# Attention of a fused diffusion step: probabilities signalled and turned in parts, value products in another order of banks, finer waits for banks

## The chip, the cores and the metric

One core of a Trainium2 chip. The metric is the device time of one execution in microseconds (us); of several runs the median counts. All tensors are float32.

## The reference, cut to what matters

The step is one trunk layer: adaLN modulation, a mixer (latent attention beside a long convolution, both gated), layer norm, an expert-choice feed-forward with 16 experts, and a second layer norm. It runs on 128 context tokens and 256 latent tokens. The change touches only the attention:

```
kv    = (kv_all @ w_ukv).reshape(keys, 8, 128 + 128)
s     = einsum('qhd,khd->hqk', q_nope, k_nope) + einsum('qhr,kr->hqk', q_rope, k_rope)
p     = softmax(s * 192 ** -0.5)
attn  = einsum('hqk,khd->qhd', p, v)
```

There are 8 heads. Context tokens attend to the 128 context keys. Latent tokens attend to 384 keys: 128 cached ones and their own 256. The latents' rotary queries are turned by a 2-D rotation before the scores.

## The kernel before, in words

The program is written by hand, engine by engine, with semaphores. TensorE (PE), VectorE (DVE), ScalarE (ACT), GpSimd (POOL) and SyncE (SP) each have one list of instructions in a fixed order. SP streams all large weights through a ring of 6 slots of 2 MB and refills a slot when the engine that used it signals. POOL issues small loads. Order of the work: conditioning and filter spectra, query and key-value projections, **attention**, the projections of the convolution branch (L1190) with modulation sums on DVE, the convolution (`hyena`), the gates (`gates`, L780 and L795), the output product and routing (L810 to L875), the 16 experts (L989, L1024), the last norms.

PSUM has eight banks `ps[0]` to `ps[7]` of 128x512. Attention takes these steps, in the function `attention` of the PE block (L604 to L696) and its counterparts on DVE (L1592 to L1624) and ACT (L1263 to L1305):

- **Rotation.** PE multiplies the four packs of rotary queries by a permutation into banks 0 to 3 (L611). DVE reads each bank, multiplies and adds (L1595 to L1597), and signals `rot_done` per pack.
- **Turned keys.** Meanwhile PE transposes the key-value latents and the rotary keys into banks 4, 5 and 6 (L615, L617). ACT copies them out (L1265, L1266) and signals `kvT_done` three times.
- **Value products.** PE waits for `kvT_done` 3, `rot_done` 4 and `rq_done` 1 (L620 to L622). Then it makes eight products of 128x512, number m into bank m, each from two halves of the latents (L629). ACT copies bank after bank (L1269) and signals `val_done` each time. PE waits for all eight (L632).
- **Heads.** `keys(h)` makes the turned keys of a head in bank 0 (L638), ACT copies them (L1279). `scores(h)` makes three tiles of scores in two banks, 1 and 2 or 3 and 4 (L654, L655). DVE takes the maxima (L1605, L1607), ACT the exponentials and their sums (L1287). DVE inverts the sums (L1615), scales the three tiles of `prob` in place (L1618) and signals `prob_done` once. `turn(h)` transposes seven blocks of 128x128 into banks 5 and 6 (L664, L670). DVE copies them (L1623, L1624), and `attend(h)` multiplies by the values into bank 7 (L679, L681), which ACT copies (L1293).

The order on PE sets how the heads overlap (L685 to L696): in turn h stand `scores(h+1)`, `keys(h+2)`, `turn(h)`, `attend(h-1)`. The last two heads have no keys to make, so `turn(6)` stands straight behind `scores(7)`, and `turn(7)` behind `attend(5)`.
The wait for all eight copies, the one signal of the three scalings, and the wait and order in the turn are:

```
pe.wait_ge(S["val_done"], 8)
...
for tile, c0, c1 in ((0, 0, P), (1, P, 512), (2, 512, 896)):
    ins = dve.tensor_scalar(pr, pr, srr[:, h % 2, tile:tile + 1], None, ALU.mult)
ins.then_inc(S["prob_done"], 1)
...
pe.wait_ge(S["prob_done"], h + 1)
pe.transpose(ps[5][:, 0:P], pr[:, 0:P], ident)
for kb in range(3):
    for tile in range(2):
```

Of the kernel before, what the change touches and what calls it, by code (L numbers as in the profile page):

```python
# [14 lines left out]
ALU = mybir.AluOpType  # L15
ACT = mybir.ActivationFunctionType
# [54 lines left out]
def build(nc, t, consts, outs, mods_dram):  # L71
# [6 lines left out]
    with ExitStack() as ctx:  # L78
# [5 lines left out]
        ps = [ctx.enter_context(nc.psum_tensor(f"ps{i}", [P, 512], F32)) for i in range(8)]  # L84
# [15 lines left out]
        vals = view(A_MG, 4, H * VH)  # L100
# [435 lines left out]
        def _(pe):  # L536
# [67 lines left out]
            def attention(n):  # L604
# [13 lines left out]
                mm.then_inc(S["kvT_ps"], 1)  # L618

                pe.wait_ge(S["kvT_done"], 3)  # L620
                pe.wait_ge(S["rot_done"], 4)
                pe.wait_ge(S["rq_done"], 1)  # L622
                for kb in range(4):
                    for half in range(2):
                        m = 2 * kb + half
                        for k in range(2):
                            rhs = w[:, k, half * 1024:(half + 1) * 1024]\
                                .rearrange("p (h c) -> p h c", c=256)[:, :, NOPE:256]
                            mm = pe.matmul(ps[m][:, :].rearrange("p (h c) -> p h c", c=P),  # L629
                                           kvT[:, k, kb * P:(kb + 1) * P], rhs, start=(k == 0), stop=(k == 1))  # L630
                        mm.then_inc(S["val_ps"], 1)
                pe.wait_ge(S["val_done"], 8)  # L632

                def keys(h):
                    if h >= 1:
                        pe.wait_ge(S["kT_done"], h)
                    for k in range(2):
                        mm = pe.matmul(ps[0][:, :], w[:, k, h * 256:h * 256 + NOPE], kvT[:, k, :],  # L638
                                       start=(k == 0), stop=(k == 1))
                    if h == H - 1:  # L640
                        release(mm, n)
                    else:
                        mm.then_inc(S["kT_ps"], 1)

                def scores(h):
                    pe.wait_ge(S["kT_done"], h + 1)
                    if h >= 2:
                        pe.wait_ge(S["exp_done"], 3 * (h - 1))
                    r0 = 64 * (h % 2)
                    b0, b1 = ps[1 + 2 * (h % 2)], ps[2 + 2 * (h % 2)]  # L650
                    for tile, out, k0, k1 in ((0, b0[:, 0:P], 0, P), (1, b0[:, P:512], P, 512),
                                              (2, b1[:, 0:384], P, 512)):
                        tok = slice(tile * P, (tile + 1) * P)
                        pe.matmul(out, qN[:, h, tok], kT[:, h % 2, k0:k1], start=True, stop=False)  # L654
                        mm = pe.matmul(out, qR[r0:r0 + ROPE, h // 2, tok], krT[r0:r0 + ROPE, k0:k1],  # L655
                                       start=False, stop=True)
                    mm.then_inc(S["sc_ps"], 1)

                def turn(h):
                    pe.wait_ge(S["prob_done"], h + 1)  # L660
                    if h >= 1:
                        pe.wait_ge(S["pT_done"], h)
                    pr = prob[:, h % 2, :]
                    pe.transpose(ps[5][:, 0:P], pr[:, 0:P], ident)  # L664
                    for kb in range(3):
                        for tile in range(2):
                            out = (ps[5][:, P + tile * P:2 * P + tile * P] if kb == 0 else
                                   ps[6][:, (kb - 1) * LS + tile * P:(kb - 1) * LS + (tile + 1) * P])
                            c0 = P + tile * 384 + kb * P
                            mm = pe.transpose(out, pr[:, c0:c0 + P], ident)  # L670
                    mm.then_inc(S["pT_ps"], 1)
# [530 lines left out]
        def _(act):  # L1202
# [63 lines left out]
            act.activation(krT, ps[6][:, :], ACT.Copy).then_inc(S["kvT_done"], 1)  # L1266
            for m in range(8):
                act.wait_ge(S["val_ps"], m + 1)
                act.activation(vals[:, m // 2, (m % 2) * 512:(m % 2 + 1) * 512], ps[m][:, :], ACT.Copy)\  # L1269
                   .then_inc(S["val_done"], 1)  # L1270

            def keys_copy(h):
# [127 lines left out]
        def _(dve):  # L1400
# [210 lines left out]
            for h in range(H):  # L1611
                if h + 1 < H:
                    maxima(h + 1)
                dve.wait_ge(S["exp_done"], 3 * (h + 1))
                link(dve.reciprocal(srr[:, h % 2, :], srs[:, h % 2, :]))  # L1615
                for tile, c0, c1 in ((0, 0, P), (1, P, 512), (2, 512, 896)):
                    pr = prob[:, h % 2, c0:c1]
                    ins = dve.tensor_scalar(pr, pr, srr[:, h % 2, tile:tile + 1], None, ALU.mult)  # L1618
                ins.then_inc(S["prob_done"], 1)
                dve.wait_ge(S["pT_ps"], h + 1)  # L1620
                if h >= 2:
                    dve.wait_ge(S["av_ps"], h - 1)
                dve.tensor_copy(probT[:, h % 2, 0:384], ps[5][:, 0:384])  # L1623
                dve.tensor_copy(probT[:, h % 2, 384:896], ps[6][:, :]).then_inc(S["pT_done"], 1)  # L1624
# [446 lines left out]
```

## Time and profile before

| | us |
|---|---|
| Median of 3 runs | 2279.92 (2279.8, 2279.92, 2284.39) |
| The profiled execution, its own time | 2281.06 |
| Its span, from the first to the last instruction | 2279.3 |
| PE busy in the span | 2146.2 (94%) |
| DVE busy | 785.5 (34%) |
| ACT busy | 133.7 (6%) |

The profiled execution is 1.14 us longer than the median; 1.76 us of its time lie outside its span. Positions below are us from the start of the span. Attention on PE lies between 212.1 and 312.6. In an interval view, the granted clock of TensorE stands as a share of full speed: 1.00 is 2.4 GHz, 0.50 is 1.2 GHz. The end of a matmul in the trace is modelled and reaches past the start of the next one, so the pace of PE is read from starts. "Idle before" is the time in which an engine had nothing running ahead of an instruction, and the name behind it is what released it.

### The profile page before, as it was taken

The numbers are of one execution on the slowest core, as the hardware profiler recorded it, in microseconds if no ns is written. First come the engines' busy times: TensorE is split into PE (matmuls) and PEld (weight loads), VectorE is DVE, ScalarE is ACT, GpSimd is POOL, SyncE is SP. The second block draws the span as 40 slices with busy tenths as digits, with TensorE's granted clock in tenths as the row PEclk, the third lists the DMA queues.
The fourth block names the chain that finished last, engine by engine and source line by source line (L and its number), as shares of the span: only waits on it lengthen the run. The fifth ranks groups of instructions, "written<-read, shape, count | busy, mean of one in ns | idle before, by whom it ended". The sixth has DMA issues, their size and how long they took to land.

```text
span 2279.3 us, 18554 instructions
## 1 busy us (share of the span) xinstructions
PE 2146.2 (94%) x8142; PEld 1033.2 (45%) x8142; DVE 785.5 (34%) x1072; ACT 133.7 (6%) x280; POOL 64.2 (3%) x101
## 2 busy tenths in 40 slices
PE   5999999999999999999999899999999999988886
PEld 2455455556555555555444543333333333322222
DVE  4321365645537668610123512222211222221114
ACT  1111310000000000000000100000000000000000
POOL 1010000010000001000100000000000000000001
PEclk9899999999999999999999899999999999999998
DMA  9983036642256566772798499999999999999993
GB/s 345 375 332 111 0 113 222 210 134 97 100 177 221 213 228 244 258 249 83 284 384 329 167 388 428 427 427 428 428 427 428 429 427 427 428 427 428 428 427 155
DMA packets 159035, 674.22 MB, mean 296 GB/s; under 512 B 8241, under 2 KB 84747, under 8 KB 123561
## 3 DMA queue, kind: packets, MB, share of 16 engines
q1 hardware_dynamic: 152642, 650.02, 72.2%
q0 software_dynamic: 5408, 19.79, 2.3%
q10 hardware_dynamic: 904, 3.22, 0.4%
q8 instruction: 64, 1.05, 0.2%
q14 instruction: 17, 0.14, 0.0%
HBM read 666.48 MB, written 6.52 MB: 295 GB/s over the span
## 4 chain that ended last, share of the span: by engine, by line
PE 68%; DMA 27%; DVE 4%; issue 1%; ACT 0%; ACTq 0%; DVEq 0%
PE ps L780 15%; DMA ring<-in_w_up_dram 13%; DMA ring<-in_w_gate_dram 13%; PE ps L989 9%; PE ps L1190 7%; PE ps L795 7%; PE ps L810 7%; PE ps L710 4%; PE ps L1024 3%; PE ps L587 2%; PE ps L599 1%; PE ps L552 1%; PE ps L1166 1%; PE ps L930 1%; PE ps L655 1%; DMA arena<-in_hy_filt_freq_dram 1%
## 5 line engine op out<-in xcount | busy, mean ns | idle before, releaser
L989 PE MATMUL ps<-ring,arena 128*64 128x512 f32 (+1 forms) x2048 | 468.7, 601 | 36.7 <-DMA ring<-in_w_gate_dram 26.5
L780 PE MATMUL ps<-arena,ring 128*128 128x384 f32 x1024 | 331.9, 486 | 0.0
L989 PEld LDWEIGHTS ps<-ring,arena 128*64 128x64 f32 (+1 forms) x2048 | 140.6, 137 | 354.3 <-issue 258.6
L1433 DVE SCALAR_TENSOR_TENSOR arena<-ring,arena 128x2048 f32<-128x2048 f32 x120 | 282.2, 2352 | 53.6 <-DMA ring<-in_w_ada_dram 48.8
L780 PEld LDWEIGHTS ps<-arena,ring 128*128 128x128 f32 x1024 | 194.3, 190 | 137.5 <-issue 2.6
L1912 DVE TENSOR_TENSOR arena<-ps,arena 128x512 f32<-128x512 f32 x180 | 116.0, 686 | 390.7 <-PE ps L930 390.7
L1024 PE MATMUL ps<-ring,arena 128*64 128x512 f32 x1024 | 226.1, 595 | 11.1 <-DMA ring<-in_w_down_dram 8.6
L810 PE MATMUL ps<-ring,arena 128*128 128x512 f32 x384 | 168.5, 598 | 3.1 <-DVE arena L1727 3.1
L795 PE MATMUL ps<-arena,ring 128*128 128x384 f32 x512 | 166.4, 486 | 0.0
L1190 PE MATMUL ps<-arena,ring 128*128 128x384 f32 x512 | 165.6, 486 | 0.0
L1024 PEld LDWEIGHTS ps<-ring,arena 128*64 128x64 f32 x1024 | 71.1, 137 | 153.4 <-issue 131.2
L1190 PEld LDWEIGHTS ps<-arena,ring 128*128 128x128 f32 x512 | 97.2, 190 | 68.2 <-issue 0.9
L795 PEld LDWEIGHTS ps<-arena,ring 128*128 128x128 f32 x512 | 97.3, 190 | 67.8
L810 PEld LDWEIGHTS ps<-ring,arena 128*128 128x128 f32 x384 | 72.8, 192 | 92.8 <-issue 89.1
L1978 DVE TENSOR_TENSOR arena<-ps,arena 128x512 f32<-128x512 f32 x16 | 11.1, 692 | 263.5 <-PE ps L1024 263.5
L930 PE MATMUL ps<-arena 48*128 48x512 f32 x360 | 101.6, 641 | 0.0
L710 PE MATMUL ps<-arena,ring 128*128 128x384 f32 x256 | 83.7, 486 | 1.1 <-DVEq L1642 1.1
L710 PEld LDWEIGHTS ps<-arena,ring 128*128 128x128 f32 x256 | 48.4, 190 | 34.9 <-DVEq L1642 1.3
L1723 DVE TENSOR_TENSOR arena<-ps,arena 128x384 f32<-128x384 f32 x16 | 8.8, 552 | 152.4 <-PE ps L795 152.3
L930 PEld LDWEIGHTS ps<-arena 48*128 48x128 f32 x360 | 27.1, 184 | 73.1 <-issue 73.1
L1630 DVE SCALAR_TENSOR_TENSOR arena<-ps,arena 128x127 f32<-128x127 f32 (+1 forms) x48 | 17.8, 412 | 100.5 <-ACT arena L1317 56.7
L1756 DVE TENSOR_TENSOR ps<-ps,arena 128x512 f32<-128x512 f32 x12 | 8.4, 700 | 107.4 <-PE ps L810 107.4
(304 smaller groups left out, 1361.2 us busy)
## 6 DMA issues: line engine op xcount, KB each, us to landing
ring<-in_w_gate_dram SPq DMA_DIRECT2D x64, 2048.0 KB, 23.4
ring<-in_w_up_dram SPq DMA_DIRECT2D x64, 2048.0 KB, 24.8
ring<-in_w_down_dram SPq DMA_DIRECT2D x64, 2048.0 KB, 25.6
ring<-in_w_ada_dram SPq DMA_DIRECT2D x32, 2048.0 KB, 14.3
ring<-in_w_in_dram SPq DMA_DIRECT2D x29, 2048.0 KB, 8.5
ring<-in_w_out_dram SPq DMA_DIRECT2D x24, 2048.0 KB, 12.2
ring<-in_w_ada_dram SPq DMA_DIRECT2D x32, 1024.0 KB, 15.6
ring<-in_w_o_mla_dram SPq DMA_DIRECT2D x8, 1024.0 KB, 11.2
```

The source lines that it names most:

```text
L552: mm = pe.matmul(ps[7][32 * g:32 * g + 2, :], condT[:, :, 2 * k + j], w[:, j, g // 2, g % 2 * 512:g % 2 * 512 + 512], start=(k == 0 and j ...
L587: mm = pe.matmul(ps[j][:, 0:NT], w[:, k, j * P:(j + 1) * P], hT[:, 8 * h + k, :], start=(h == 0 and k == 0), stop=(h == 1 and k == 7))
L710: mm = pe.matmul(ps[x0_bank(i)][:, 0:NT], slot(n, KD, 256)[:, k, i % 2 * P:(i % 2 + 1) * P], hT[:, k, :], start=(k == 0), stop=(k == KD - 1))
L780: mm = pe.matmul(ps[j][:, 0:NT], w[:, k, j * P:(j + 1) * P], hT[:, k, :], start=(k == 0), stop=(k == KD - 1))
L795: mm = pe.matmul(ps[4 + 2 * half + j][:, 0:NT], w[:, half, k, j * P:(j + 1) * P], src[:, k, :], start=(k == 0), stop=(k == 7))
L810: mm = pe.matmul(ps[cb % 2][:, :], mergedT[:, TILES[p], 8 * half + k, :], w[:, k, :], start=(half == 0 and k == 0), stop=(half == 1 and k ...
L930: pe.matmul(ps[SCATTER_BANKS[q % 5]][:, :], comb[r0:r0 + 48, tile, :], ye[r0:r0 + 48, u % 2, :], start=True, stop=True).then_inc(S["cb_ps" ...
L989: mm = pe.matmul(ps[j // 4][64 * half:64 * half + m, :], xe_w[g % 2][:, c0:c0 + m], w[:, k4, half * 512:(half + 1) * 512], start=(k == 0), ...
L1024: mm = pe.matmul(ps[3 + u % 2][64 * half:64 * half + 64, :], hidT[:, k % 4, 64 * (k // 4):64 * (k // 4) + 64], w[:, k2, u * 512:(u + 1) * ...
L1190: mm = pe.matmul(ps[2 * (hy_n % 3) + j][:, 0:NT], w[:, k, j * P:(j + 1) * P], hT[:, k, :], start=(k == 0), stop=(k == KD - 1))
L1433: ins = dve.scalar_tensor_tensor(sums[:, c, :], w[:, j, :], col, sums[:, c, :], ALU.mult, ALU.add)
L1912: dve.tensor_tensor(out, ps[SCATTER_BANKS[q % 5]][:, :], out, ALU.add).then_inc(S["cb_used"], 1)
```

## The change

Four edits. DVE signals each of the three scalings of `prob`, and PE waits ahead of the first transpose for one of them, ahead of the first latent tile's three for the second, and ahead of the other latent tile's three for the third; the transposes now go tile by tile and no longer key block by key block. The value products start in bank 4 and go round (4, 5, 6, 7, 0, 1, 2, 3). The wait for the rotation stands ahead of the fifth product (bank 0). The one wait for all eight copies of value banks becomes three: `keys(0)` waits for the fifth copy (bank 0), `scores(0)` for the seventh, `scores(1)` for the eighth.

```diff
@@ -618,22 +618,24 @@
                 pe.wait_ge(S["kvT_done"], 3)
-                pe.wait_ge(S["rot_done"], 4)
                 pe.wait_ge(S["rq_done"], 1)
                 for kb in range(4):
+                    if kb == 2:
+                        pe.wait_ge(S["rot_done"], 4)
                     for half in range(2):
-                        m = 2 * kb + half
+                        m = (2 * kb + half + 4) % 8
...
                         mm.then_inc(S["val_ps"], 1)
-                pe.wait_ge(S["val_done"], 8)
 
                 def keys(h):
                     if h >= 1:
                         pe.wait_ge(S["kT_done"], h)
+                    else:
+                        pe.wait_ge(S["val_done"], 5)
...
                     if h >= 2:
                         pe.wait_ge(S["exp_done"], 3 * (h - 1))
+                    else:
+                        pe.wait_ge(S["val_done"], 7 + h)
...
                 def turn(h):
-                    pe.wait_ge(S["prob_done"], h + 1)
                     if h >= 1:
                         pe.wait_ge(S["pT_done"], h)
                     pr = prob[:, h % 2, :]
+                    pe.wait_ge(S["prob_done"], 3 * h + 1)
                     pe.transpose(ps[5][:, 0:P], pr[:, 0:P], ident)
-                    for kb in range(3):
-                        for tile in range(2):
+                    for tile in range(2):
+                        pe.wait_ge(S["prob_done"], 3 * h + 2 + tile)
+                        for kb in range(3):
@@ -1266,7 +1271,7 @@
                 act.wait_ge(S["val_ps"], m + 1)
-                act.activation(vals[:, m // 2, (m % 2) * 512:(m % 2 + 1) * 512], ps[m][:, :], ACT.Copy)\
+                act.activation(vals[:, m // 2, (m % 2) * 512:(m % 2 + 1) * 512], ps[(m + 4) % 8][:, :], ACT.Copy)\
                    .then_inc(S["val_done"], 1)
@@ -1615,8 +1620,7 @@
                     pr = prob[:, h % 2, c0:c1]
-                    ins = dve.tensor_scalar(pr, pr, srr[:, h % 2, tile:tile + 1], None, ALU.mult)
-                ins.then_inc(S["prob_done"], 1)
+                    dve.tensor_scalar(pr, pr, srr[:, h % 2, tile:tile + 1], None, ALU.mult).then_inc(S["prob_done"], 1)
```

## Rows read from the trace of the kernel before

**Rows 1.** The chain that ended last, in order of time: start, us, what.
```profile
212.12 1.97 PE ps L611 x8
...
218.29 15.49 PE ps L629 x32
...
312.79 154.80 PE ps L1190 x480
...
1510.53 24.78 DMA ring<-in_w_gate_dram
```

**Rows 2.** Timeline ahead of the value products: start us, us, engine, line.
```profile
215.12 0.27 PE L617 MATMUL ps<-arena 128*128 128x128 f32 x1
...
216.40 0.60 ACT L1266 ACTIVATE arena<-ps 128x512 f32<-128x512 f32 x1
...
217.71 0.42 DVE L1597 TENSOR_TENSOR arena<-arena 128x256 f32<-128x256 f32 x1
```

**Rows 3.** Stretches: us, busy us of each engine, granted clock, DMA share, GB/s.
```profile
217.90:221.30 3.40, 3.01 (x4) 1.50 (x5) 0.23 (x1) 0.00 (x0) 0.00 (x0) 0.50 0.08 34
...
240.00:300.00 60.00, 55.34 (x196) 28.31 (x194) 22.80 (x64) 20.26 (x55) 0.00 (x0) 1.00 0.09 26
...
299.80:303.20 3.40, 1.42 (x4) 0.29 (x2) 1.88 (x7) 0.49 (x3) 0.00 (x0) 1.00 0.58 183
303.20:306.60 3.40, 2.81 (x11) 2.65 (x12) 1.55 (x4) 1.36 (x5) 0.00 (x0) 0.51 0.00 0
```

**Rows 4.** Waits of PE in attention (205 to 320): total us, times, longest.
```profile
PE ps L664 <- DVE arena L1618: 6.7, 8, 2.6
PE ps L629 <- issue: 2.9, 1, 2.9
```

**Rows 5.** Timeline at the end of the value products.
```profile
233.80 0.60 ACT L1269 ACTIVATE arena<-ps 128x512 f32<-128x512 f32 x1 [1.12 <-PE ps L629]
...
234.45 1.98 PE L638 MATMUL ps<-arena,ring 128*128 128x512 f32 x4 [0.69 <-ACT arena L1269]
```

**Rows 6.** Timeline of one head (turn 2), PE and DVE.
```profile
264.83 1.98 PE L638 MATMUL ps<-arena,ring 128*128 128x512 f32 x4
...
266.47 0.95 DVE L1618 TENSOR_SCALAR arena<-arena 128x128 f32<-128x128 f32 x3
...
267.47 0.33 PE L664 MATMUL ps<-arena 128*128 128x128 f32 x1 [0.66 <-DVE arena L1618]
...
267.64 0.82 PE L670 MATMUL ps<-arena 128*128 128x128 f32 x6
...
268.29 0.39 PE L679 MATMUL ps<-arena 128*128 128x128 f32 x2
```

**Rows 7.** Groups by line and shape, 205 to 320: busy us, mean ns.
```profile
L1618 DVE TENSOR_SCALAR arena<-arena 128x384 f32<-128x384 f32 x16 | 5.9, 414 | 0.0
...
L1618 DVE TENSOR_SCALAR arena<-arena 128x128 f32<-128x128 f32 x8 | 2.3, 286 | 0.3
```

**Rows 8.** Timeline, a signalled DVE instruction and the next.
```profile
212.83 0.42 DVE L1595 TENSOR_TENSOR arena<-ps,arena 128x256 f32<-128x256 f32 x1 [0.30 <-PE ps L611]
213.17 0.41 DVE L1596 TENSOR_TENSOR arena<-arena 128x256 f32<-128x256 f32 x1
```

**Rows 9.** Timeline of the turn of head 6.
```profile
303.79 0.47 PE L664 MATMUL ps<-arena 128*128 128x128 f32 x1 [2.57 <-DVE arena L1618]
...
304.06 1.49 PE L670 MATMUL ps<-arena 128*128 128x128 f32 x6
...
305.34 0.63 PE L679 MATMUL ps<-arena 128*128 128x128 f32 x2
```

**Rows 10.** Timeline of PE, the transposes of the input.
```profile
28.15 5.65 PE L1046 MATMUL ps<-arena 128*128 128x128 f32 x36 [1.39 <-DVE arena L1533]
```

**Rows 11.** Stretches, with the columns of rows 3.
```profile
30.00:33.00 3.00, 3.00 (x21) 2.07 (x21) 3.00 (x7) 0.00 (x0) 0.00 (x0) 1.00 1.00 306
...
1300.00:1310.00 10.00, 10.00 (x44) 7.01 (x43) 1.41 (x3) 0.68 (x4) 0.00 (x0) 0.66 0.01 2
```

## The prediction, before the changed kernel was run

> **What bounds the kernel now.** The chain that ended last comes first. The reader is to see that in attention it keeps coming back to TensorE, passes into 154.80 us of projections without a break at 312.79, and is carried by the weight stream only from about 1510 on [rows 1]. A gain must come out of TensorE's order or its waits, not out of another engine's busy time. So time saved in attention is kept if everything behind it hangs on TensorE. It does: at 1300 to 1310 the DMA engines are idle (share 0.01, 2 GB/s) [rows 11], so the experts' stream, which decides the last 770 us, starts when TensorE frees slots of the ring and moves with it. I pass the whole saving on to the end. A difference of under 0.2% (4.56 us) cannot be told from no change here.
>
> The list of TensorE's waits in attention has few lines. Three matter: 6.7 us in eight times ahead of the turns (L664, for the scalings L1618), 2.9 us once ahead of the value products (L629) [rows 4], and 0.69 us once ahead of the first keys (L638) [rows 5]. The change aims at all three. I cost each from the timeline.
>
> **Earlier start of the value products.** Before, they start at 218.29 [rows 1], behind the last addition of the rotation, which ends at 217.71 + 0.42 = 218.13. The last copy of the turned keys ends at 216.40 + 0.60 = 217.00 [rows 2]. With the rotation's wait moved to the fifth product only that copy is waited for. ACT's signals reach TensorE in 0.05 us (233.80 + 0.60 = 234.40, start at 234.45 [rows 5]), so the start is 217.05. Gain 218.29 - 217.05 = **1.24 us**. The moved wait costs nothing: four products are 16 passes at about 0.43 us (the spacing inside the four passes of L638: 1.98 less a last record of about 0.69, over 3 [rows 6]), so bank 0 is wanted at about 223.9, 5.8 us after the rotation is done. On DVE and ACT nothing is added here; ACT copies eight banks in the same order of products.
>
> **The clock of the value products.** From 217.90 to 221.30 the granted clock is 0.50, with 3.01 us of products in it [rows 3]; at full clock they would take half, so 1.5 us are lost. What TensorE did before: 2.9 us of waiting [rows 4]. The same happened at 303.20: the clock was still 1.00 from 299.80 with 1.42 us of work and then the wait of 2.6 us, and 0.51 behind it. From 240 to 300 it stays at 1.00 [rows 3], with waits of about 0.7 us in it [rows 6]. The new wait is 2.9 - 1.24 = 1.65 us. Between 0.7 and 2.6 us no row decides; the bounds are 0 and 1.5. I take **1.5 us**: TensorE works on its transposes until 215.12 + 0.27 = 215.39 [rows 2], so the engine stands for only 1.65 us where it stood for 2.9 before the one fall, and for 2.6 before the other. This is the weakest term.
>
> **The copies' wait.** The last copy of a value bank starts at 233.80, the first keys at 234.45 [rows 5]. The last product's stream is over about 0.25 us ahead of its modelled end of 233.76, at 233.51 (in rows 6 the four passes of L638 begin over 4 x 0.43 = 1.72 us and their record ends at 1.98). Bank 0 is copied fifth, three products of four passes or 5.2 us earlier, so the keys follow at 233.51. Gain **0.94 us**. Behind them, ACT's copy of the last bank (until 234.40 minus what is gained) is over long before the keys' copy is due 1.98 us after 233.51. The new waits of the scores of heads 0 and 1 cover copies that stand on ACT ahead of the keys' copy, which they wait for anyway: 0.
>
> **The turn in parts.** In a middle head the three scalings take 0.95 us from 266.47, and the first transpose follows their end at 267.47; the transposes run to 268.29, where the next product starts [rows 6]. Seven transposes in 0.82 us, the later ones (268.29 - 267.64) / 6 = 0.108 us apart. The single scalings take 0.286 and 0.414 us [rows 7], in sum 1.11 against 0.95 together, so they overlap by 0.08 each and end at about 266.76, 267.09 and 267.42. Afterwards the first transpose goes at about 266.82 (keys' stream over at 266.55), three at 267.14, and only three are left when the last scaling ends at 267.42. These start at 267.47 or, queued, at 267.53. The work behind the turn starts four transposes earlier: 4 x 0.108 = **0.43 us a head**. The wait for the last scaling stays, and it is what remains late; before the turn there will still be about 0.3 us of it. Six heads (0 to 5) follow this pattern: 2.58 us.
>
> Head 6 has no keys to hide the chain of maxima, reciprocal and scalings; its turn starts at 303.79 after 2.57 us, at half clock, and its next product at 305.34 [rows 9, 3]. Afterwards the first transpose goes at 303.13. If the clock holds, the last three start at 303.79 and the turn ends 0.82 - 0.43 = 0.39 later at 304.18: gain **1.16 us**. If it falls, six transposes are left at 303.52, each (305.34 - 304.06) / 6 = 0.213 us: end 304.80, gain 0.54. The bounds are these; I take 1.16, since the wait shrinks below both that came before a fall. Head 7 waits behind the copies of turn 6 and its own scalings, and gains its **0.43 us**.
>
> **What the signals cost.** Two more signals a head on DVE. If they ended the overlap of the scalings, the chain would be 0.17 us longer a head, 1.4 us over eight; from below 0. The nearest row is L1595, which signals: the next instruction starts 0.34 us after it though it takes 0.42 [rows 8]. The overlap survives a signal, so I take 0. Two more waits a turn on TensorE: the second and third find the scaling done or nearly so. What queues behind them is only the turn and attend of a finished head. I take 0, because the present first transpose follows two waits and its releaser by 0.05 us [rows 6]; the upper end is priced as a rival.
>
> **Sum.** 1.24 + 1.5 + 0.94 + 2.58 + 1.16 + 0.43 = 7.85 us. From the profiled execution's 2281.06 this gives 2273.2; that execution was 1.14 us over the median, so on the median 2279.92 - 7.85 = **2272.1 us**.
>
> **The rivals.**
>
> The clock still falls at both places. Then the 1.5 us goes and head 6 gains 0.54: 1.24 + 0.94 + 2.58 + 0.54 + 0.43 = 5.73, so 2274.2 us; with one fall 2272.7 or 2273.6. For it: both waits stay longer than any that the clock survived in attention. Against: both shrink, the first nearly by half. There is also a way to this end that asks what TensorE did before it stood. Behind the last rotation product, over by about 214.1 [rows 1], it only transposes before it waits. If transposes do nothing for the clock, what comes before the new start is still 3 us without a product, as long as the stall that made it fall, and it falls again at 2273.6 or 2274.2. Against that stand the input's transposes, which follow an idle 1.39 us [rows 10]: the clock is 1.00 through 30 to 33 with nothing else on TensorE [rows 11]. The Trainium skill ("TensorE: Matmul & The Clock Gate", Part 4: PE-mode transpose) has that rule: the full clock does not engage in transpose mode. By it the first gain would be 1.24 and not 2.74; the trace at 30 to 33 does not agree with it. I give one fall or two 0.33.
>
> The gain is not made or not kept: the signals end the overlap (1.4 us) while the clock falls twice, 5.73 - 1.4 = 4.3 us, so 2275.6; or some later stage has slack that takes most of it. Against the second: the unbroken 154.80 us of TensorE behind attention and the idle DMA at 1300 [rows 1, 11]. A third way to the same end is noise: one of three runs came out 4.5 us above the others, and a median that caught it would stand at 2276.6. Together 0.12.
>
> Slower than before: a wait in the middle of the transposes keeps the weight loads behind it from being pulled ahead. The place is the second and third wait of each turn, 16 in all. The worst price in the rows is the 0.66 us that TensorE now stands ahead of a turn [rows 6]. If each costs that, and the parts bring nothing (8 x 0.43 = 3.4 us less gain), it is 16 x 0.66 - (7.85 - 3.44) = 6.2 us slower: 2286.1. It decides from 4.41 / 16 = 0.28 us a wait on, and from 0.56 us for slower by 0.2%. Against: the 0.66 us is the scaling's length showing, not the price of a wait, and from the release to the transpose pass 0.05 us. 0.03.
>
> **How the numbers follow.** My forecast holds 0.52, one or two falls of the clock 0.33, little or no gain 0.12, slower 0.03. The first two lie over 4.56 us below the median (under 2275.4), so faster has 0.85, same 0.12, slower 0.03. The range must hold 8 in 10. Downwards, a later stretch at half clock may move when everything comes 8 us earlier, and one such was worth 1.5 us [rows 3]: 2270.4. Upwards it takes in 2275.6 and the run that came out late: 2276.6.
>
> **What would show it.** Value products start right behind ACT L1266 and before the rotation's last addition, with the clock at 1.00 throughout; the keys of head 0 follow without a wait. A middle head's period, from one turn to the next, is 0.43 us shorter, with three groups of transposes and a wait of about 0.3 us ahead of the first. Attention ends some 7.8 us earlier, and the first group of L1190 as well; the length from there to the end is unchanged. The prediction is wrong if scalings start 0.08 us further apart, if transposes behind a satisfied wait start later than 0.108 us after the one before, if the clock is at 0.50 in either place, or if the saving at 312 is not found at 1300.

## The result

| | before | changed |
|---|---|---|
| Median of 20 runs, us | 2284.42 | 2278.03 |
| Runs lie between, us | 2279.01 and 2289.13 | 2272.28 and 2282.04 |
| The profiled execution, us | 2281.06 | 2278.03 |
| Its span, us | 2279.3 | 2276.2 |

The ratio of the runs is 0.9968, with an interval of 0.9960 to 0.9977: 7.3 us of 2284, where 7.85 of 2280 were forecast; the medians lie 6.39 us apart. A second comparison on another occasion gave 0.9965 (0.9954 to 0.9976). Two of the 20 runs of the changed kernel took 3201.37 and 2820.6 us at a mean granted clock of 0.65 and 0.75 (0.98 to 0.99 in the others), for a reason that is not known, and are left out of the second line and of the ratio; without them the median is 2277.85. The change is faster as forecast, and the size is close. The predicted time, 2272.1 us with a range up to 2276.6, is too low all the same, and 2278.03 lies outside the range: the kernel before has its median at 2284.42, 4.5 us above the 2279.92 that three runs had shown.

### The profile page after: what moved, and what is told of

It is laid out like the page before. It is cut to its first block, busy times and chain, and to the rows that moved or that the text cites. A ratio compares the mean times of both kernels' runs of the same rounds, so it can differ in the third digit from the quotient of the medians.

```text
span 2276.2 us, 18556 instructions
## 1 busy us (share of the span) xinstructions
PE 2146.8 (94%) x8142; PEld 1034.4 (45%) x8142; DVE 785.6 (35%) x1072; ACT 133.6 (6%) x280; POOL 64.2 (3%) x101
## 4 chain that ended last, share of the span: by engine, by line
PE 68%; DMA 28%; DVE 3%; issue 0%; ACT 0%; ACTq 0%; DVEq 0%
PE ps L785 15%; DMA ring<-in_w_gate_dram 14%; DMA ring<-in_w_up_dram 14%; PE ps L994 9%; PE ps L1195 7%; PE ps L800 7%; PE ps L815 7%; PE ps L715 4%; PE ps L1029 2%; PE ps L587 2%; PE ps L599 1%; PE ps L552 1%; PE ps L1171 1%; PE ps L935 1%; PE ps L659 1%; DMA arena<-in_hy_filt_freq_dram 1%
## 5 line engine op out<-in xcount | busy, mean ns | idle before, releaser
L1195 PE MATMUL ps<-arena,ring 128*128 128x384 f32 x512 | 165.6, 486 | 0.0
L1195 PEld LDWEIGHTS ps<-arena,ring 128*128 128x128 f32 x512 | 97.2, 190 | 68.2 <-issue 0.9
```

The source lines that it names most:

```text
L1195: mm = pe.matmul(ps[2 * (hy_n % 3) + j][:, 0:NT], w[:, k, j * P:(j + 1) * P], hT[:, k, :], start=(k == 0), stop=(k == KD - 1))
```

## The profile after

The chain of the changed kernel, start and length in us. Its lines are shifted: L611 is still the rotation, L630 are the value products, L640 the keys, L1195 the projections behind attention.

```profile
215.03 1.97 PE ps L611 x8
219.97 14.00 PE ps L630 x32
233.97 1.73 PE ps L640 x4
...
263.27 1.91 PE ps L640 x4
...
271.91 1.91 PE ps L640 x4
...
309.02 154.80 PE ps L1195 x480
...
1507.28 24.98 DMA ring<-in_w_gate_dram
```

Measured from the first rotation product, which starts at 215.03 and not at 212.12 as in [rows 1], everything in attention is shorter. The value products start after 4.94 us instead of 6.17. A middle head takes 271.91 - 263.27 = 8.64 us, which was 9.08. In the middle heads the chain now stays on TensorE, where the maxima on DVE used to stand in it. The projections (L1195) take 154.80 us as before.

The timeline around the start of the value products:

```profile
219.31 0.60 ACT L1271 ACTIVATE arena<-ps 128x512 f32<-128x512 f32 x1
...
219.97 14.00 PE L630 MATMUL ps<-ring,arena 128*128 128x512 f32 x32 [1.67 <-ACT arena L1271]
...
220.61 0.42 DVE L1602 TENSOR_TENSOR arena<-arena 128x256 f32<-128x256 f32 x1
```

They start 0.06 us behind the last copy of the turned keys (219.31 + 0.60 = 219.91) and 1.1 us before the rotation's last addition ends. The waits of TensorE in the stage (205 to 320), to set beside [rows 4]:

```profile
PE ps L668 <- DVE arena L1623: 2.0, 1, 2.0
PE ps L630 <- ACT arena L1271: 1.7, 1, 1.7
PE ps L658 <- ACT arena L1284: 1.4, 2, 0.7
```

Of eight waits ahead of the turns one is listed, the one of head 6; that of the first keys is gone. The stretches, with the columns of [rows 3]:

```profile
219.00:222.00 3.00, 2.03 (x5) 1.06 (x6) 1.82 (x5) 0.93 (x3) 0.00 (x0) 1.00 0.70 295
296.90:300.30 3.40, 1.40 (x6) 0.64 (x6) 2.34 (x8) 0.96 (x3) 0.00 (x0) 1.00 0.57 180
300.30:303.80 3.50, 3.50 (x14) 3.03 (x13) 2.25 (x7) 0.89 (x4) 0.00 (x0) 0.51 0.00 0
303.80:307.00 3.20, 2.79 (x17) 2.10 (x15) 1.16 (x2) 0.86 (x2) 0.00 (x0) 1.00 0.00 0
```

At the value products the clock is 1.00, as forecast. At the turn of head 6 it falls again, to 0.51 from 300.30 on, in the middle of the turn. A middle head (turn 2), to set beside [rows 6]:

```profile
263.20 1.98 PE L640 MATMUL ps<-arena,ring 128*128 128x512 f32 x4
...
264.85 0.94 DVE L1623 TENSOR_SCALAR arena<-arena 128x128 f32<-128x128 f32 x3
...
265.28 0.30 PE L668 MATMUL ps<-arena 128*128 128x128 f32 x1
...
265.52 0.88 PE L675 MATMUL ps<-arena 128*128 128x128 f32 x6
...
266.23 0.39 PE L684 MATMUL ps<-arena 128*128 128x128 f32 x2
```

The scalings end at 264.85 + 0.94 = 265.79, and the next product starts at 266.23, 0.44 us later; it was 0.87 (267.42 to 268.29). The first of the six transposes begin before the last scaling is done. And the last two heads, to set beside [rows 9]:

```profile
299.85 0.30 PE L668 MATMUL ps<-arena 128*128 128x128 f32 x1 [2.00 <-DVE arena L1623]
300.09 1.30 PE L675 MATMUL ps<-arena 128*128 128x128 f32 x6
301.19 0.64 PE L684 MATMUL ps<-arena 128*128 128x128 f32 x2
301.62 2.54 PE L686 MATMUL ps<-arena 128*128 128x256 f32 x6
...
302.71 0.95 DVE L1623 TENSOR_SCALAR arena<-arena 128x128 f32<-128x128 f32 x3
...
304.00 0.27 PE L668 MATMUL ps<-arena 128*128 128x128 f32 x1
304.11 0.82 PE L675 MATMUL ps<-arena 128*128 128x128 f32 x6
```

The value products of head 5 (L684, L686) run wholly at half clock and end at about 304. The scalings of head 7 are done at 302.71 + 0.95 = 303.66. So its turn, at 304.00, has no wait in front of it: TensorE itself is late.

## The experiments

All experiments are read by one length: **attention**, from the first rotation product (L611) to the first product of the projections behind it. It is 312.63 - 212.12 = 100.51 us before and 308.86 - 215.03 = 93.83 changed. When attention starts makes no difference to it: the two profiles of the changed kernel start 4.31 us apart and give 93.83 and 93.84. How long the half clock lasts at the last heads does: where it lasted 6.9 us and not 3.4, in the run with transposes below, the same turns 6 and 7 and what follows them took 0.8 us more. So the experiments are also read by their parts.

### The changed kernel again

> The changed kernel once more, five rounds beside the kernel before. Theory A (the three savings are real and kept; the level forecast from three runs of before was only too low): attention from the first rotation product to the first projection takes 93.8 us if the clock falls at turn 6 as in the first profile (100.5 before) and 92.7 if it does not; runs of before scatter from 2279 to 2289 and these from 2272 to 2282, about 7 us lower. Theory B (something behind attention gives part back): the rest, from the first projection to the end, is over 2 us longer than 1966.6 in this profile too.

Attention took 93.84 us. The rest, from the projections to the end of the span, was 1967.2 us against 1967.4 in the first profile and 1966.6 before: under 1 us of difference, so theory B falls. The ratio was 0.9965. But this execution took 2282.16 us against 2278.03, with the same program. The two profiles differ where the change has nothing: the first rotation product starts at 219.34 and not at 215.03. These 4.31 us are as much as the 4.13 us between the two times. The section on the level takes this up.

### Only the value products' part

```diff
                 def turn(h):
+                    pe.wait_ge(S["prob_done"], h + 1)
...
-                    pe.wait_ge(S["prob_done"], 3 * h + 1)
...
-                        pe.wait_ge(S["prob_done"], 3 * h + 2 + tile)
...
-                    dve.tensor_scalar(pr, pr, srr[:, h % 2, tile:tile + 1], None, ALU.mult).then_inc(S["prob_done"], 1)
+                    ins = dve.tensor_scalar(pr, pr, srr[:, h % 2, tile:tile + 1], None, ALU.mult)
+                ins.then_inc(S["prob_done"], 1)
```

The changed kernel with the turn, its order and its one signal as before.

> Only the value products' part: other banks, the rotation's wait at the fifth product, three waits for copies; probabilities signalled and turned as before. Theory A: start 1.23 us earlier, 1.5 us from the clock, 0.95 us from the copies' wait, so attention 100.5 - 3.7 = 96.8 us and a time about 3.7 us under before. Theory B (the clock term was luck of where the stall lay): the clock is at 0.50 in the first products as before, attention 98.3 us.

Attention took 308.67 - 211.82 = 96.86 us, the ratio was 0.9975 (0.9964 to 0.9985). Theory A said 96.8. From the chain:

```profile
211.82 1.97 PE ps L611 x8
216.76 14.00 PE ps L630 x32
230.76 1.73 PE ps L640 x4
```

The 32 passes of the value products (L630) take 14.00 us, as in the changed kernel; at half clock in the first ones they took 15.49 [rows 1]. Theory B, luck of where the wait lay, has nothing for it: in all nine profiles with the early start the wait is 1.66 or 1.67 us and the clock stays at 1.00, and in all four with the late one the wait is 2.9 us and the clock falls.

### Only the turn in three parts

```diff
                 def turn(h):
-                    pe.wait_ge(S["prob_done"], h + 1)
...
+                    pe.wait_ge(S["prob_done"], 3 * h + 1)
...
+                        pe.wait_ge(S["prob_done"], 3 * h + 2 + tile)
...
-                ins.then_inc(S["prob_done"], 1)
```

The kernel before with the turn, the order of transposes and the three signals of the changed one.

> Only the turn in three parts with its signals; value products as before. Theory A: six heads at 0.43 us, so 2.6 us, and for heads 6 and 7 between 0.4 (clock falls at turn 6) and 1.6 us; attention 100.5 - 3.0 = 97.5 us, or 96.3 with the clock kept. Theory B (the parts pay only together with the early start): a middle head keeps its 9.08 us.

Attention took 97.63 us (theory A with the clock falling: 97.5), the ratio was 0.9983 (0.9971 to 0.9995). Two neighbouring heads in its chain are 268.96 - 260.32 = 8.64 us apart:

```profile
223.03 15.68 PE ps L629 x32
...
260.32 1.91 PE ps L638 x4
268.96 1.92 PE ps L638 x4
```

The two parts alone save 3.65 and 2.88 us, together 6.53; both at once save 6.68. They add up and do not need each other.

### Three signals, one wait

```diff
-                    pe.wait_ge(S["prob_done"], 3 * h + 1)
+                    pe.wait_ge(S["prob_done"], 3 * h + 3)
                     pe.transpose(ps[5][:, 0:P], pr[:, 0:P], ident)
                     for tile in range(2):
-                        pe.wait_ge(S["prob_done"], 3 * h + 2 + tile)
```

The edit is shown against the experiment before.

> Three signals a head and the new order of the transposes, but TensorE waits for all three ahead of the first transpose; value products as before. Theory A (signals and order are free): the three scalings take 0.95 us together and a middle head 9.08 us, attention 100.5 us. Theory B (each signal ends the overlap of two scalings): the scalings take 1.11 us and a middle head 9.25 us, attention 101.8 us.

From the timeline of turn 2; the scalings still take 0.94 us together:

```profile
266.61 0.94 DVE L1618 TENSOR_SCALAR arena<-arena 128x128 f32<-128x128 f32 x3
...
267.70 0.30 PE L664 MATMUL ps<-arena 128*128 128x128 f32 x1 [0.75 <-DVE arena L1618]
```

So signals do not end their overlap, and theory B falls. A small cost stands elsewhere: the first transpose starts 0.15 us after the scalings' end (267.55), where it was 0.05 before [rows 6], and from turn 0 to turn 5 it took 44.22 us, 0.34 more than the 43.88 of the kernel before. The wait for the copies now stands ahead of the wait for the scalings, and the traces show that this is the reason. Turn 0 has no wait for copies, and there the first transpose follows its release by 0.06 us, with three signals and the new order of transposes too:

```profile
249.91 0.94 DVE L1618 TENSOR_SCALAR arena<-arena 128x128 f32<-128x128 f32 x3
...
250.91 0.33 PE L664 MATMUL ps<-arena 128*128 128x128 f32 x1 [0.66 <-DVE arena L1618]
```

In all profiles in which the copies' wait, already satisfied, stands first, the transpose of every later turn that the scalings release comes 0.15 us after its release. In those with the old order it comes 0.06 us after it. Attention took 102.14 us. Beyond 0.34 us that comes from the end: the clock stayed at half through the turn of head 7 too, to 310.3, and turn 7 started 4.50 us after turn 6, against 4.07.

### The wait for all copies put back

```diff
+                pe.wait_ge(S["val_done"], 8)
+
                 def keys(h):
                     if h >= 1:
                         pe.wait_ge(S["kT_done"], h)
-                    else:
-                        pe.wait_ge(S["val_done"], 5)
...
-                    else:
-                        pe.wait_ge(S["val_done"], 7 + h)
```

> The changed kernel with the one wait for all eight copies put back ahead of the first keys. Theory A: the first keys stand 0.95 us again, attention 93.8 + 0.95 = 94.8 us. Theory B (the keys' copy on ACT, which stands behind all value copies, sets the scores anyway): 93.8 us.

Attention took 94.51 us. The first keys stand behind ACT's last copy again, for 0.7 us of listed wait. From the value products to the first transpose of turn 0 it is 30.41 us against 29.45: the 0.95 us are back, as theory A says. The last heads gave 0.3 us of it back in this profile, because the clock fell 0.2 us ahead of turn 6 and not 0.5 us behind its start, and was back 0.7 us ahead of turn 7 instead of 0.2.

### The late start put back

```diff
+                pe.wait_ge(S["rot_done"], 4)
                 pe.wait_ge(S["rq_done"], 1)
                 for kb in range(4):
-                    if kb == 2:
-                        pe.wait_ge(S["rot_done"], 4)
```

> The changed kernel with the rotation's wait put back ahead of the first value product, the new banks kept. Theory A (the early start is worth itself and the clock): TensorE stands 2.9 us, the clock falls to 0.50 in the first products, attention 93.8 + 1.23 + 1.5 = 96.5 us. Theory B (the clock does not hang on this wait's length): the clock stays at 1.00 and attention is 95.1 us.

Attention took 96.60 us, theory A 96.5. The wait ahead of the products is 2.9 us again, and the clock falls to 0.51, as the stretch behind their start shows (columns of [rows 3]):

```profile
221.10:224.10 3.00, 3.00 (x5) 1.26 (x4) 0.00 (x0) 0.60 (x1) 0.00 (x0) 0.51 0.00 0
```

The first value product starts 6.17 us after the first rotation product (4.94 changed), and from it to turn 0 it is 31.13 us (29.45 changed). So the early start is worth 1.23 us by itself and 1.7 through the clock; 0.1 us came back at the last heads.

### Idle products ahead of turn 6

```diff
+                    if h == H - 2:
+                        pe.wait_ge(S["kT_done"], H)
+                        for _ in range(2):
+                            pe.matmul(ps[0][:, :], ident, vals[:, 0, 0:512], start=True, stop=True)
                     turn(h)
```

> The changed kernel with two idle products of 128x512 (four passes, 1.7 us) into bank 0, whose result nobody reads, in the 2.0 us that TensorE stands ahead of turn 6. Theory A (the half clock from turn 6 on costs 1.2 us of the two last heads): with work in the wait the clock stays at 1.00 through turn 6 and value products 5, turn 7 is released by the scalings, attention 92.7 us. Theory B (the clock falls at turn 7 instead, where a wait then opens): 93.5 to 94.3 us.

Its timeline, the idle products (L701), the two turns (L668) and the last value products (L684):

```profile
294.59 1.99 PE L701 MATMUL ps<-arena 128*128 128x512 f32 x4
296.67 0.30 PE L668 MATMUL ps<-arena 128*128 128x128 f32 x1
...
299.52 0.30 PE L668 MATMUL ps<-arena 128*128 128x128 f32 x1 [0.22 <-DVE arena L1627]
...
302.83 0.46 PE L684 MATMUL ps<-arena 128*128 128x128 f32 x2 [0.67 <-ACT arena L1302]
```

The clock is 1.00 throughout, turn 7 waits for its scalings again (0.22 us), and attention takes 92.59 us, theory A 92.7. Work that computes nothing made the stage 1.24 us shorter. So the half clock, and not the chain on DVE, had cost the last two heads this much; with the clock back, the chain sets what is left.

### Value products of head 5 ahead of turn 6

```diff
+                    if h == H - 2:
+                        attend(h - 1)
                     turn(h)
-                    if h:
+                    if h and h != H - 2:
                         attend(h - 1)
```

> The changed kernel with the value products of head 5 put ahead of the turn of head 6, into the 2.0 us that TensorE stands there. Theory A (the half clock at turn 6 costs, because it stretches the value products of head 5 until TensorE itself makes turn 7 late): the clock stays at 1.00, turn 7 is released by the scalings again, attention about 92.2 us. Theory B (the chain maxima, scalings, copies sets heads 6 and 7 whatever TensorE does): within 0.3 us of 93.8.

The first transposes of turns 6 and 7 in its timeline:

```profile
302.63 0.30 PE L668 MATMUL ps<-arena 128*128 128x128 f32 x1 [0.29 <-DVE arena L1625]
...
305.49 0.45 PE L668 MATMUL ps<-arena 128*128 128x128 f32 x1 [1.74 <-DVE arena L1625]
```

Attention took 93.96 us, the number of theory B. Its reason does not hold, since the idle products made the same two heads 1.24 us shorter. The wait ahead of turn 6 shrank from 2.0 to 0.3 us, but one of 1.74 us opened ahead of turn 7, where the moved products used to stand, and the clock fell there (0.50 from 305.2 to 308.6). Moving the same work from one wait to the next gained nothing.

### Value products ahead of each turn

```diff
+                    if 1 <= h <= H - 2:
+                        attend(h - 1)
                     turn(h)
-                    if h:
+                    if h == H - 1:
                         attend(h - 1)
```

> The changed kernel with the value products of head h-1 ahead of the turn of head h for h from 1 to 6. Theory A (what is left of the wait ahead of a turn and inside it, about 0.55 us of a middle head's 8.64, is covered by the 1.5 us of value products): a middle head takes 8.1 us, attention 92.2 - 5 x 0.55 = 89.5 us, the time about 4 us under the changed kernel. Theory B (the turn comes later, so the copies and the next maxima on DVE do too): a middle head stays at 8.6 us or gets longer.

Two neighbouring keys in its chain:

```profile
263.68 1.91 PE ps L640 x4
...
271.88 1.91 PE ps L640 x4
```

A middle head takes 8.20 us, 0.44 less than changed and 0.1 more than forecast. Attention took 91.86 us and not 89.5: theory A holds for the middle heads, but as in the experiment before the clock fell at turn 7, behind the same 1.74 us. Of the 2.4 us short of the forecast 1.8 stand in its base, the 92.2 us that the experiment before had not reached, and 0.5 in the five middle heads. The ratio to the kernel before was 0.9949 (0.9931 to 0.9966).

### The last waits filled with useful work

```diff
+                    if h == H - 2:
+                        first_hy(0, 2)
+                    if h == H - 1:
+                        first_hy(2, 6)
                     turn(h)
                     if h == H - 1:
                         attend(h - 1)
+                        first_hy(6, 7)
```

`first_hy(k0, k1)` makes steps k0 to k1 of the first projection behind attention in bank 0, which is free once the last keys are copied. The projections leave these seven out of their own loop.

> The kernel with the value products ahead of the turns, and seven of the sixteen steps of the first projection behind attention (0.65 us each, bank 0) put into the last waits: two ahead of turn 6, four ahead of turn 7, one ahead of the last value products. Theory A (the chain on DVE and ACT of the last two heads can be covered, and then the clock holds): the clock is 1.00 from the value products to the projections, and from the first rotation product to the modulation sum inside the projections it takes 241.8 us against 246.8 with the value products first alone and 248.8 in the changed kernel; the time about 5 us lower than with the value products first. Theory B (the last heads are held by their own chain): the projections gain what was moved but the clock still falls, 244 us or more.

TensorE's waits from 205 to 320 in its trace:

```profile
PE ps L630 <- ACT arena L1285: 1.7, 1, 1.7
PE ps L658 <- ACT arena L1298: 1.4, 2, 0.7
PE ps L611 <- issue: 0.6, 1, 0.6
```

No wait ahead of a turn is left in the list, and the clock is 1.00 from the value products to the projections. From the first rotation product to the modulation sum it took 455.68 - 213.73 = 241.95 us, theory A 241.8; it was 255.47 before, 248.79 changed and 246.83 with the value products first alone. From there to the end of the span it is 1812.3 us, against 1812.4 in the changed kernel, so the gain is kept. The median of six runs was 2270.6 us, the ratio 0.9941 (0.9924 to 0.9957), the lowest of the study. Against the kernel of the experiment before that is 4.9 us in the trace and 4.7 in the medians. The ratios, each to runs of the kernel before on its own occasion, differ by only 0.0008 (1.8 us) and their intervals overlap, so the size of this step rests on the trace.

### More satisfied waits

```diff
-                        pe.wait_ge(S["prob_done"], 3 * h + 2 + tile)
                         for kb in range(3):
+                            pe.wait_ge(S["prob_done"], 3 * h + 2 + tile)
```

> The changed kernel with a wait for the same, already satisfied signal ahead of each of the six transposes, so four more waits a turn and 32 in all. Theory A (a satisfied wait costs nothing on TensorE): a middle head takes 8.64 us, attention 93.8 us. Theory B (each wait keeps the weight loads behind it from being pulled ahead): 0.05 us or more a wait, a middle head 8.85 us or more, attention 95.5 us or more.

Attention took 93.83 us, to the hundredth what it took without the 32 waits. In its timeline turn 3 starts at 274.07 behind turn 2 at 265.43, 8.64 us:

```profile
265.43 0.30 PE L668 MATMUL ps<-arena 128*128 128x128 f32 x1
265.67 0.88 PE L675 MATMUL ps<-arena 128*128 128x128 f32 x6
...
274.07 0.30 PE L668 MATMUL ps<-arena 128*128 128x128 f32 x1
```

Satisfied waits between the transposes are free here, and the price of the slower rival, 0.28 us a wait or more, is not found. They are not free everywhere: directly ahead of a wait that is still open one costs 0.09 us, as the experiment with three signals showed.

### Transposes in the long wait

```diff
+                pe.wait_ge(S["rq_done"], 1)
+                for i in range(22):
+                    pe.transpose(ps[7][:, i % 4 * P:(i % 4 + 1) * P], kr[:, i % 4, :], ident)
                 pe.wait_ge(S["kvT_done"], 3)
                 pe.wait_ge(S["rot_done"], 4)
-                pe.wait_ge(S["rq_done"], 1)
```

The kernel before, with work that computes nothing.

> The kernel before, with 22 transposes (0.108 us each, 2.4 us, into bank 7, result not read) in the 2.9 us that TensorE stands ahead of the value products. Theory A (any work of TensorE, transposes too, keeps the clock): the clock is 1.00 in the first value products and attention takes 100.5 - 1.5 = 99.0 us. Theory B (transposes do nothing for the clock): it falls to 0.50 as before and attention takes 100.5 us.

The added transposes (L622) and the value products (L631) in its timeline:

```profile
218.00 2.56 PE L622 MATMUL ps<-arena 128*128 128x128 f32 x22
221.10 13.97 PE L631 MATMUL ps<-ring,arena 128*128 128x512 f32 x32 [0.54 <-DVEq L1600]
```

The value products take 13.97 us, and from them to turn 0 it is 31.04 us against 32.54 before: 1.5 us, theory A. The clock is 1.00 from 219 to 224 (it fell behind the same wait, unfilled, in all four profiles that have it), and from 218.0 to about 220.4 TensorE did nothing but transposes. Attention took 99.87 us and not 99.0, since the clock stayed at half longer at the last heads (6.9 us, 3.4 before), as with the three signals. The Trainium skill ("TensorE: Matmul & The Clock Gate", Part 4: PE-mode transpose) says that the full clock does not engage in transpose mode. This run does not agree with it as far as it goes: the clock was at 1.00 ahead of the transposes and stayed there through them. Whether transposes alone would raise it from half is not shown.

## Why the size of the prediction held and its level did not

**The sum, term by term**, from the traces before and after:

| step of the prediction | forecast, us | measured, us | from |
|---|---|---|---|
| earlier start of the value products | 1.24 | 1.23 | first rotation product to first value product, 6.17 and 4.94 |
| clock of the value products, and the copies' wait | 1.5 + 0.94 | 2.43 | first value product to scores of head 0, 18.83 and 16.40 |
| the turn in parts, heads 0 to 5 | 2.58 | 2.61 | scores of head 0 to the product behind turn 5, 58.41 and 55.80 |
| head 6 | 1.16 | 0.79 | from there to the product behind turn 6, 9.81 and 9.02 |
| head 7 and the end of attention | 0.43 | -0.38 | from there to the projections, 7.29 and 7.67 |
| **sum** | **7.85** | **6.68** | attention, 100.51 and 93.83 |

The first three lines are within 0.03 us. Each was also shown alone: the late start put back costs 2.9 us up to turn 0 with its clock, the wait for copies is 0.95 us up to turn 0, the turn alone gives a head of 8.64 us.

**The step that failed in the sum is the clock at head 6.** The prediction took the shorter wait (2.0 us, it was 2.57) to be harmless, since it was below both waits that came before a fall. The clock fell. The prediction had named a clock of 0.50 in either place as a sign that it is wrong. What came true is the rival with one fall, which gave 0.54 + 0.43 = 0.97 us for the last two heads; measured were 0.41. Head 6 itself gave more than the rival said (0.79), since the clock fell only inside the turn; head 7 lost 0.38 where 0.43 were to be gained. That is a consequence that the working left out: the value products of head 5 stand at half clock between turns 6 and 7, take 2.54 us where they took 1.90, and TensorE, not the scalings, then releases turn 7. Filling the wait with idle products gave the 1.24 us back. With it the last two heads gave 1.65 us where 1.59 were forecast, and the sum is 7.92. The last two lines of the table hold to some 0.8 us only, by which the same turns differed with the length of the half clock; three profiles of the changed kernel's turns (the experiment with more waits is the third) agree within 0.03 us.

The prediction had no row between waits of 0.7 and 2.6 us and placed both new waits, 1.65 and 2.0 us, on the good side without one. The same choice came true ahead of the value products and failed at turn 6, so the 1.5 us of the clock there were right in part by luck. The waits of the fourteen profiles of the study sort by length: the clock held with 1.66 or 1.67 us ahead of the value products (nine profiles) and fell with 1.74 us (two), 2.0 (six), 2.57 to 2.66 (four) and 2.9 (four). That the length alone decides is not shown, as 1.67 and 1.74 us stand at different places with different work around them. The rival with the transposes fell: by it the clock would have fallen in the value products of the changed kernel, and it was 1.00. The slower rival fell with the 32 free waits. The zero for the new waits was right, but not its reason: the two waits of the row stood in the other order, and the new order made the first transpose 0.09 us later. In a middle head that is hidden, because the last scaling sets the end: the next product stands 1.38 us behind the scalings' start, 1.39 by the prediction.

**The saving was kept.** From the projections to the end of the span it took 1966.62 us before, 1967.38 and 1967.18 changed. In all profiles of the study but that with steps moved out of this stretch it lies between 1964.8 and 1968.7. This part of the argument, from the unbroken TensorE work and the idle DMA [rows 1, 11], held to under 1 us. The two profiled executions differ by only 3.03 us because the changed one enters attention 2.91 us later: 6.68 - 2.91 - 0.76 = 3.01.

**The step that made the number wrong is the level.** The prediction subtracted 7.85 from 2279.92, the median of three runs. The median of 20 is 2284.42, so the base of the sum was 4.5 us too low, beside 1.17 us of the sum itself. With the median of 20 the same sum gives 2276.6, and 2277.7 with the measured 6.68; measured were 2278.03. The range took in one late run upwards (2276.6), but only as a small chance, and not that the base itself was at the fast edge of what the kernel does. Three runs of 2279.8, 2279.92 and 2284.39 had said that single runs lie 4.5 us apart; two against one is no ground to place the median at the lower.

**Where the level comes from.** Fourteen profiles, of kernels that are all the same up to attention, show it in the stretch from 40 to 70 and in the start of the first rotation product. Three of them follow, with the columns of [rows 3]. The kernel with idle products ahead of turn 6:

```profile
40.00:70.00 30.00, 29.06 (x117) 13.28 (x116) 19.25 (x30) 6.69 (x12) 0.00 (x0) 0.77 1.04 398
```

The changed kernel, first profile:

```profile
40.00:70.00 30.00, 29.06 (x112) 12.68 (x112) 19.25 (x30) 6.69 (x12) 0.00 (x0) 0.72 1.04 394
```

The changed kernel again:

```profile
40.00:70.00 30.00, 30.00 (x81) 12.49 (x79) 18.53 (x29) 5.83 (x11) 0.00 (x0) 0.54 1.02 387
```

All fourteen in groups:

| mean granted clock, 40 to 70 | profiles | first rotation product starts at, us |
|---|---|---|
| 0.77 | 7 (the kernel before among them) | 211.8 to 213.7 |
| 0.72 | 3 | 214.9 to 215.2 |
| 0.66 | 2 | 215.9 and 216.9 |
| 0.54 | 2 | 217.8 and 219.3 |

The clock is not only a record: twelve passes of 65x512 that begin at about 39.5 take 5.39 us in the kernel before and 8.17 us in the changed kernel again. TensorE is busy for 29 to 30 of these 30 us in all of them, with no wait over 0.64 us, so it is not a long wait that sets how long the clock stays at half. Inside the first and the last line, what is left goes with the stretch from 100 to 210, whose clock is 1.00 in some profiles and 0.98 in the others: 212 and 213.7 in the first line, for instance. In the third line it is 0.98 in both, and their 1 us is not explained. The profile of the kernel before is one of the earliest, with 212.12, and its execution (2281.06) is 3.4 us under the median of 20. The 7.5 us between the first and the last start here are as wide as most of the scatter of the runs (2279 to 2289). Later runs of the kernel before bear it out. There are 48 on three occasions, each with its mean granted clock: the 13 at 0.981 took 2287.95 to 2289.18 us, and the 6 at 0.985 or 0.986 took 2279.61 to 2284.45. As an estimate, 0.004 of 2284 us is 9 us, about the width of the scatter. So the slower executions are those with more half clock; that it lies in the stretch from 40 to 70 in them too is an inference, as none of them was profiled. What decides in a given run how long the clock stays at half there was not tested and stays open.

## What to carry to other kernels

Before a time is forecast from a few runs, look whether their spread comes from one stretch: here 7 us of scatter arose before the changed part, and a length between two marks in the trace resolved some hundredths of a us where 20 whole runs resolved 2 us. Price a wait on TensorE with the clock that may fall behind it, and follow the half clock through all work that stands there, also that which used to be hidden. Where a chain on other engines leaves TensorE standing, later independent work in a free bank can be worth more than a finer signal: here the finer signals gave 2.9 us, and seven projection steps and a changed order another 6.8 us in the trace, as much as the whole change.

## What the runs showed of the hardware that was not expected

- The clock fell with waits of 2.0 us (turn 6, six profiles) and 1.74 us (turn 7, two), and not with one of 1.67 us (value products, nine). It also stayed at half for a good part of 40 to 70 with TensorE busy 29 of 30 us.
- 22 transposes in a wait of 2.9 us kept the clock at 1.00 and made the value products 1.5 us shorter.
- 32 satisfied waits between the transposes on TensorE cost nothing (93.83 us with and without them). But a satisfied wait directly ahead of an open one started the first transpose 0.15 us after its release, and 0.06 with no such wait or with the open one first.
- 16 more signals on DVE cost nothing: three scalings took 0.94 us with three signals and 0.95 with one.
